# A small transform and the way back moved behind other tiles in the second mixer

### What is the reference?

```python
proj = rmsnorm_2(h, g_mix) @ w_in
u = short_conv(proj[..., :s_hy])                    # x0, x1, v
y = fft_long_conv(v * x1, k_full, skip) * x0        # U = rfft(v*x1), irfft(U * K)
y_hy = y @ hy_out
# for both directions of proj[..., s_hy:s_rx]:
a = exp(log_a); b = sqrt(-expm1(2 * log_a)) * i * xc
h_t = a_t * h_{t-1} + b_t                           # scan
y_rg = ((h_f + h_b) * gelu(rg_g)) @ rg_out
gl = proj[..., s_rg:] + b_gate
merged = sigmoid(gl[..., :D]) * y_hy + sigmoid(gl[..., D:]) * y_rg
h = h + merged @ w_out
```

### Which lines change?

TensorE's small transform, `spectrum(1)`, goes from behind the sixth tile of `rgg` to behind the eighth, and each part of the way back from behind `gl` tile m to behind tile m + 2. On VectorE the low part of the eighth `rgg` tile goes into the first spectrum, the memset of the small spectrum's buffer ahead of the first spectrum, and the low parts of the first seven `gl` tiles to earlier places in the order.

```diff
@@ spectrum(n), VectorE
                 if n == 1:
-                    link(V.memset(ys[0:2 * NM, 2, 0, :], 0.0))
                     V.tensor_tensor(ys[re, 2, 0, :], ps[re, 0, :], kre[re, 2, :], ALU.mult)
...
                 link(V.tensor_tensor(ys[:, 1, 1, :], ys[:, 1, 1, :], kre[:, 1, :], ALU.mult))
+                lo(rgg_at + 7)
                 V.tensor_tensor(ps[:, 0, :], ps[:, 0, :], ys[:, 1, 0, :], ALU.subtract)
@@ the order on VectorE
             lo(rgg_at + 4)
+            link(V.memset(ys[0:2 * NM, 2, 0, :], 0.0))
             spectrum(0)
-            lo(rgg_at + 7)
+            lo(gl_at)
             power(0)
+            lo(gl_at + 1)
             power(1)
             driven(0)
-            lo(gl_at)
+            lo(gl_at + 2)
             spectrum(1)
-            lo(gl_at + 1)
+            lo(gl_at + 3)
             scans(0, 0, 4)
-            lo(gl_at + 2)
+            lo(gl_at + 4)
             scans(0, 4, 8)
-            lo(gl_at + 3)
+            lo(gl_at + 5)
             conv_done(0)
             conv_done(1)
-            lo(gl_at + 4)
+            lo(gl_at + 6)
             driven(1)
-            lo(gl_at + 5)
             conv_done(2)
             conv_done(3)
-            lo(gl_at + 6)
             scans(1, 0, 4)
             lo(gl_at + 7)
@@ TensorE
                 tile(START["rgg"] + n, side_bank(n)[:, 0:T], h_real).then_inc(chunk_done, 1)
-                if n in (1, 5):
+                if n in (1, 7):
                     spectrum(n // 4)
...
                 tile(START["gl"] + m, side_bank(m)[:, 0:T], h_real).then_inc(chunk_done, 1)
-                if m < HYT:
-                    conv_back(m)
+                if 2 <= m < HYT + 2:
+                    conv_back(m - 2)
```

### What does the profiler show before the change?

One profiled execution on the slowest core, in us unless ns is written; L12 is line 12 of the kernel. 1 busy time (PEld: TensorE's weight loads), 2 busy tenths in 40 slices (PEclk: granted clock), 3 DMA queues, 4 the chain that ended last, 5 costly groups with the idle time before them and its releaser, 6 DMA issues.

```text
span 1781.6 us, 33842 instructions
## 1 busy us (share of the span) xinstructions
PE 1743.1 (98%) x12106; PEld 1598.2 (90%) x12106; DVE 1203.4 (68%) x2223; ACT 846.7 (48%) x1292; POOL 824.7 (46%) x339
## 2 busy tenths in 40 slices
PE   9999999999999999989999999999999999999998
PEld 8999888888989998967999999999998888888997
DVE  6755797474365667669565999999995555544444
ACT  5444633556554446595354555444443333344444
POOL 4666676743756665600026889200014444444442
PEclk9999999998999999999999999999999999999999
DMA  7655544532545554533554555443345555555553
GB/s 245 211 183 188 183 154 153 178 108 71 178 153 185 183 186 154 177 120 107 178 190 154 173 183 176 154 131 120 129 143 189 189 188 189 189 185 180 187 187 119
DMA packets 85764, 296.21 MB, mean 166 GB/s; under 512 B 10484, under 2 KB 14549, under 8 KB 85542
## 3 DMA queue, kind: packets, MB, share of 16 engines
q1 hardware_dynamic: 82688, 290.82, 49.2%
q10 hardware_dynamic: 2982, 4.09, 0.8%
HBM read 293.83 MB, written 1.05 MB: 166 GB/s over the span
## 4 chain that ended last, share of the span: by engine, by line
PE 66%; issue 15%; POOL 12%; DVE 5%; ACT 1%; DMA 0%; POOLq 0%; SPq 0%; DVEq 0%; ACTq 0%
POOL ring_lo L556 12%; PE ps L1950 11%; PE ps L1952 10%; PE ps L1951 10%; PE ps L2481 7%; PE ps L2482 7%; PE ps L2483 7%; PE ps L2523 3%; PE ps L2069 2%; PE ps L2189 2%; PE ps L2070 2%; PE ps L2071 2%; DVE ring_lo L1222 1%; PE ps L2014 0%; DVE arena L1424 0%
## 5 line engine op out<-in xcount | busy, mean ns | idle before, releaser
L1952 PE MATMUL ps<-h_hi,ring_lo 128*128 128x256 f32 (+1 forms) x2432 | 685.1, 282 | 0.0
L556 POOL TENSOR_TENSOR ring_lo<-ring,peer_split 128x1024 fp32r<-128x1024 f32 x128 | 315.3, 2463 | 464.2 <-ACT peer_split L674 458.5
L1952 PEld LDWEIGHTS ps<-h_hi,ring_lo 128*128 128x128 f32 x2432 | 459.2, 189 | 0.0
L556 POOL TENSOR_TENSOR ring_lo<-ring,main_hi 128x1024 fp32r<-128x1024 f32 x113 | 283.7, 2510 | 193.8 <-ACT main_hi L674 173.2
L674 ACT ACTIVATE peer_split<-ring 128x1024 fp32r<-128x1024 f32 x256 | 270.2, 1056 | 206.0 <-PE ps L2483 206.0
L556 POOL TENSOR_TENSOR ring_lo<-ring,more_hi 128x1024 fp32r<-128x1024 f32 x87 | 224.0, 2575 | 278.4 <-ACT more_hi L674 273.5
L1950 PE MATMUL ps<-h_hi,peer_split 128*128 128x256 f32 x1024 | 292.0, 285 | 3.4 <-POOL ring_lo L556 2.1
L1951 PE MATMUL ps<-h_lo,peer_split 128*128 128x256 f32 x1024 | 287.5, 281 | 0.0
L674 ACT ACTIVATE main_hi<-ring 128x1024 fp32r<-128x1024 f32 x159 | 167.5, 1057 | 124.4 <-DMA ring<-in_stream 92.4
L1950 PE MATMUL ps<-h_hi,main_hi 128*128 128x256 f32 (+1 forms) x776 | 222.4, 287 | 0.5 <-ACT arena L991 0.4
L1951 PE MATMUL ps<-h_lo,main_hi 128*128 128x256 f32 (+1 forms) x776 | 218.7, 282 | 0.0
(11 more groups left out here) (457 smaller groups left out, 3360.4 us busy)
## 6 DMA issues: line engine op xcount, KB each, us to landing
ring<-in_stream SPq DMA_DIRECT2D x550, 512.0 KB, 3.3
x<-in_x SPq DMA_DIRECT2D x4, 256.0 KB, 5.5
arena<-in_decay ACTq DMA_DIRECT2D x4, 256.0 KB
arena<-in_keys ACTq DMA_DIRECT2D x1, 1024.0 KB, 5.4
out<-h SPq DMA_DIRECT2D x4, 256.0 KB, 2.9
arena<-in_mask ACTq DMA_DIRECT2D x1, 768.0 KB, 5.8
aux<-in_dft ACTq DMA_DIRECT2D x4, 72.0 KB
arena<-in_filter_w ACTq DMA_DIRECT2D x1, 260.0 KB
```

The lines of the kernel that those rows point to most:

```text
L556: nc.gpsimd.tensor_tensor(ring_lo[:, c % NS, :], ring[:, c % NS, :], hi_part(c).bitcast(F32), ALU.subtract).then_inc(lo_pool, 1)
L1952: return M(out, w_lo, parts[0], start=False, stop=stop, skip_group_check=True)
```

### What were the times without the change?

| | |
|---|---|
| median time | 1780.26 us |
| the profiled execution's span | 1781.6 us |
| TensorE matmul busy | 1743.1 us, 98% |
| weight load busy | 1598.2 us, 90% |
| VectorE busy | 1203.4 us, 68% |
| ScalarE busy | 846.7 us, 48% |
| GpSimd busy | 824.7 us, 46% |

### Faster or slower?

Change in run time: +0.26%.

The changed kernel takes 1785.41 us (median of 6 runs, 1783.40 to 1787.25) against 1780.30 us of the kernel before (6 runs, 1779.29 to 1781.44). The ratio is 1.0026, with a 95% interval of 1.0016 to 1.0037: slower by 0.26%.

The account below looks back on a forecast made before the run. TensorE was taken to bound the kernel there; VectorE's 3.4, 0.75 and 1.2 us, less the memset's 0.5, delay a low part 4.5 to 4.9 us, so TensorE falls back 3.6 to 4.0: 1784.0 us, range 1780.4 to 1786.6.

Parts of the forecast that it names:

- The wait that the change removes: TensorE's 5.4 us wait for the small transform: two gate tiles cover 5.7 us, last product 1.2 us later, about 1.0 stays.
- VectorE's idle time: VectorE idles about 3.4 us before the second power step, 0.75 at the second root; the last way back keeps it 1.2.
- What TensorE falls back by: At the tile whose low part began at 848.81, starting 0.9 us after it: TensorE falls back by 3.6 to 4.0 us.
- The time: Whole kernel: 1784.0 us, range 1780.4 to 1786.6; faster by over 0.2% 0.18, within 0.2% 0.35, slower by over 0.2% 0.47.
- The step that did not hold: Where the change acts TensorE bounds the kernel, its one long wait there being 5.4 us, for the small transform.
- the other side of the forecast: VectorE's idle time is taken up before the eleventh gl tile; TensorE keeps 5.4 less 1.0, giving 1775.9 us; faster 0.18.
- The rivals: Experiments' theories for the stretch: TensorE's clock halved over two gl tiles, about 3 us; way back moved, VectorE kept 1.2 us.

### Why was the prediction right?

The main cause of the slowdown: in the changed order VectorE stands idle for 3.30 and 0.78 us, because the low parts of the second and third `gl` tiles need high parts that ScalarE makes behind its square roots, and each root waits for a power step of VectorE that has only just been made. With these two high parts made ahead of the roots, and the orders of VectorE and TensorE left as changed, the stretch went from 85.43 back to 81.31 us (81.34 before the change), and the ratio to the kernel before from 1.0026 to 1.0004.

- **The wait that the change removes.** It was forecast to fall from 5.4 to about 1.0 us, since the low part inside the spectrum costs its last product 1.2 us. It fell to 0.7 us. Not forecast was that the transform itself got shorter: before it ran behind that wait at a granted clock of 0.57 and held TensorE from 803.52 to 808.20 us, 4.68 us; after, at 1.00, from 802.16 to 804.95 us, 2.79 us. These 1.9 us were not won: TensorE's next wait, for the low part of the second `gl` tile, took them up (2.19 us).
- **VectorE's idle time.** About 3.4, 0.75 and 1.2 us were forecast; 3.30, 0.78 and 1.22 us were measured, and the low part at the end of that line came 4.61 us later (4.5 to 4.9 forecast). Worked through in VectorE's own order with the durations of the trace before, each term held to a tenth of a microsecond and their sum, less the memset, to two tenths.
- **What TensorE falls back by.** 3.6 to 4.0 us were forecast from the 0.9 us between a low part and the start of its tile; 4.09 us were measured between the first spectrum and the last `gl` sigmoid, so TensorE took up only 0.5 us of the 4.61. This term was too large by 0.4 us. The shift then stays at 1.6 us between the two traces up to the end of the span, as forecast.
- **The time.** 1784.0 us with a range of 1780.4 to 1786.6 us was forecast, 1785.41 us measured; a slowdown of over 0.2% had been given a chance of 0.47, no more than even. The 1.0 us between the 4.1 us of the stretch and the 5.1 us of the medians lies inside the interval of the ratio, which runs from 2.8 to 6.6 us over the time before; it isn't explained further. The profiled execution of after lost 1.7 us at a granted clock of 0.91 ahead of the change, but nothing shows that this belongs to the change.
- **The step that did not hold** is the first one, that TensorE bounds the kernel where the change acts. The sum did not use it, since it went along VectorE's line. With the transform moved alone into the kernel before, TensorE's wait of 5.4 us became one of 5.5 us two tiles later, and the time stayed (ratio 0.9999, 0.9988 to 1.0010). Before the change it is VectorE, at work without a listed gap from 786.65 us on, that sets the time until TensorE waits for it the last time, 0.59 us at 827.54 us. Only from there to the last `gl` tile does TensorE run without a wait. Its long wait was where VectorE's order showed, not a time to be won. Nor is the time without that wait, 1775.9 us as the other side of the forecast had it, to be had by moving the transform.
- **The rivals.** The granted clock of TensorE did fall in the new waits, and the second and third `gl` tiles took 4.3 instead of 2.8 us from the start of the first matmul to that of the last. With idle matmuls that kept it at 1.00 over both tiles the stretch stayed at 85.51 us, against 85.43. The way back, moved by two tiles, keeps VectorE for 1.22 us; with its fourth result taken after four scans the stretch fell by 1.27 us to 84.16 us. The two repairs were not tried together, and whether they add up below the kernel before stays open.

The Trainium skill, "TensorE: Matmul & The Clock Gate", section "Architectural detail: the array is 16× 32×32, not 1× 128×128", says that the queues of ScalarE and VectorE are strictly first in, first out. The trace agrees: while the low part stood 3.30 us in front of VectorE's second power step, that step, whose last input ScalarE had made by 797.35 us, did not pass it and began at 810.01 us.

The Trainium skill, "Perfetto Trace Analysis", section "Identifying the Most-Contended Engine", has the engine with the highest occupancy optimized first, with TensorE judged by its weight loads or its share of peak FLOPs rather than by its matmuls. Taken over the span of the kernel before that is TensorE, 90% by its weight loads against 68% of VectorE, and moving TensorE's longest wait away left the time as it was (ratio 0.9999); in this stretch the measurement decides for VectorE. The section "Optimization Strategy" of the same page adds that the engine can change between regimes of a kernel, and with that this trace agrees: from 786.65 to 853 us VectorE, at 68% over the span, has no listed gap.

### What carries over to other kernels?

Before a wait is moved away, follow the engine that ends it: if that engine works without a gap, the wait only goes to the next thing that the engine has to deliver, as 5.4 us went to 5.5 us here. When an order is changed on one in-order engine, check each moved instruction for a partner on another engine whose own order puts it behind something that the first engine has yet to do; such a loop (power step, root, high part, low part) is paid as idle time, here 3.30 us, and the cheap repair was on the other engine, where the part that has no need to wait is put ahead.

### What was not expected of the hardware?

TensorE's granted clock was at its lower level, 1.2 of 2.4 GHz, for the first 16 or so matmuls of two tiles behind waits of 2.19 and 2.08 us in the changed kernel: a matmul of 256 columns began every 0.21 us instead of every 0.12 us, and each tile took about 1.5 us longer. A wait of much the same length does not always go with it: in the same trace the eighth `gl` tile ran at 1.00 behind 1.92 us, and with 10 and 16 idle matmuls ahead of the second and third `gl` tiles the same eighth tile fell to 0.57 behind 1.92 us, from about its fifth matmul on. What decides it is not shown. None of this made a difference to the time where a later wait took it up. It probably did where VectorE waited for the result: with the low parts of the first two `gl` tiles put ahead of the two power steps of the kernel before, TensorE's granted clock was 0.65 and 0.50 over eight microseconds and VectorE waited 3.1 us for TensorE. No run held the clock there.
